# Sigmoid and Silu of the token mixers written with Tanh

**Trace summary.** The page is one execution under the profiler, slowest core; times in us unless marked ns, Lnnn a source line. Parts: engine busy times, 40 slices in busy tenths (PEclk is TensorE's granted clock), DMA queues, the critical chain, the costliest instruction groups (busy, mean ns, idle before and its releaser), DMA issues. The chain is left out here.

```text
span 1955.0 us, 18454 instructions
## 1 busy us (share of the span) xinstructions
PE 1680.3 (86%) x5504; PEld 1020.3 (52%) x5504; DVE 1176.1 (60%) x3005; ACT 786.5 (40%) x2015; POOL 572.2 (29%) x516
## 2 busy tenths in 40 slices
PE   7999989898899798887689998769998787978776
PEld 5558878787555354534367775535553332322222
DVE  2003543211678888886766665677878998545444
ACT  2113233301344444445555553434444455333333
POOL 0000000000244443432434332334444453533331
PEclk9999999999999999988889998889999888999999
DMA  5322212235799999998999999999999999999997
GB/s 209 126 86 73 89 68 105 90 139 191 292 404 421 418 396 421 420 379 304 413 371 418 419 421 421 416 385 414 421 420 408 403 421 404 417 422 422 421 421 298
DMA packets 92948, 644.57 MB, mean 330 GB/s; under 512 B 10288, under 2 KB 11440, under 8 KB 16944
## 3 DMA queue, kind: packets, MB, share of 16 engines
q0 software_dynamic: 73728, 536.90, 67.0%
q1 hardware_dynamic: 18544, 104.39, 13.9%
q10 hardware_dynamic: 576, 2.10, 0.3%
HBM read 641.26 MB, written 2.10 MB: 329 GB/s over the span
## 5 line engine op out<-in xcount | busy, mean ns | idle before, releaser
L569 PE MATMUL wide<-arena,diag 128*128 128x512 f32 x1412 | 700.2, 638 | 186.0 <-ACT diag L795 184.3
L534 POOL DMA_INDIRECT arena<-in_uv,arena x417 | 474.8, 1139 | 1210.4 <-DVE arena L1274 521.0
L1025 DVE CUSTOM_DVE_ANT_0 arena<-arena 128x1024 f32<-128x1024 f32 x417 | 498.2, 1221 | 175.5 <-DMA arena<-in_uv,arena 174.1
L569 PEld LDWEIGHTS wide<-arena,diag 128*128 128x128 f32 x1412 | 271.8, 201 | 549.4 <-ACT diag L795 294.2
L557 PE MATMUL bank<-hT,W 128*128 128x256 f32 (+2 forms) x1600 | 407.1, 410 | 6.9 <-ACT ys L899 4.5
L557 PEld LDWEIGHTS bank<-hT,W 128*128 128x128 f32 x1600 | 309.0, 194 | 112.1 <-issue 75.9
L792 ACT ACTIVATE acts<-acts 128x1 f32<-128x1 f32 x448 | 89.4, 199 | 462.2 <-DVE acts L1025 461.9
L795 ACT ACTIVATE diag<-diag,acts 128x128 f32<-128x128 f32 x448 | 179.9, 402 | 42.0 <-ACT acts L792 0.7
L786 ACT ACTIVATE diag<-cst,arena 128x128 f32<-128x128 f32 x448 | 173.3, 387 | 0.1
L557 PE MATMUL bank<-mx,W 128*128 128x256 f32 x512 | 115.2, 379 | 0.7 <-ACT mx L958 0.7
L557 PEld LDWEIGHTS bank<-mx,W 128*128 128x128 f32 x512 | 97.0, 190 | 25.0 <-issue 13.2
(11 more groups left out here) (171 smaller groups left out, 1545.9 us busy)
## 6 DMA issues: line engine op xcount, KB each, us to landing
W<-in_w_in SPq DMA_DIRECT2D x52, 1024.0 KB, 5.1
W<-in_w_pq SPq DMA_DIRECT2D x16, 1024.0 KB, 8.7
W<-in_w_br SPq DMA_DIRECT2D x24, 512.0 KB, 6.0
W<-in_w_out SPq DMA_DIRECT2D x8, 1024.0 KB, 8.8
arena<-in_uv,arena POOLq DMA_INDIRECT x417, 12.5
W<-in_w_kv SPq DMA_DIRECT2D x4, 1024.0 KB, 13.1
hT<-in_xT SPq DMA_DIRECT2D x4, 512.0 KB, 9.1
arena<-in_x SPq DMA_DIRECT2D x4, 512.0 KB, 9.4
```

Of the source, the lines that this page charges most:

```text
L534: pool.indirect_dma_start(rows_at[spot(g)], None, a["uv"], bass.IndirectOffsetOnAxis(ap=idx[:, t, k:k + 1], axis=0))\
L569: last = mm(wide[:, 512 * c:512 * c + 512], diag[:, s, :], rows_at[s][:, D + 512 * c:D + 512 * c + 512], start=first, stop=False, skip_gro ...
L1025: ve.tensor_tensor_reduce(rows_at[s][:, 0:D], rows_at[s][:, 0:D], h2[:, t, :], 1.0, 0.0, ALU.mult, ALU.add, acts[:, 0, s:s + 1]).then_inc( ...
```

**Timings so far.**

| what | value |
|---|---|
| time, median of 3 runs | 1961.67 us (1957.3 to 1963.83) |
| the profiled execution | 1956.79 us, span 1955.0 us |
| PE busy | 1680.3 us (86%) |
| DVE busy | 1176.1 us (60%) |
| ACT busy | 786.5 us (40%) |
| POOL busy | 572.2 us (29%) |
| DMA moved | 644.57 MB, mean 330 GB/s |
| table loads before Sigmoid of the branches (L937) | 27, 34.6 us |
| table loads before Silu of `hg` (L944) | 8, 10.3 us |
| table loads before Gelu (L792, L803) | 67, 85.9 us |

**Task.**

```python
# token_mixers, h is the normalised input
proj = h @ w_in
hq, hi, hf_fwd, hf_bwd, hg, sb, sc, sh, mq, gates = jnp.split(proj, IN_SPLITS, axis=-1)
q = jax.nn.silu(hq)
o = hgrn2_direction(q, v, hf_fwd, lb[0], False) + hgrn2_direction(q, v, hf_bwd, lb[1], True)
o = o * lax.rsqrt(jnp.mean(o * o, axis=-1, keepdims=True) + EPS)
y_hg = o.reshape(B, S, HG_WIDTH) * hg_norm_g * jax.nn.silu(hg)
...
projected = jnp.einsum('bsnc,ncd->bsnd', branches, w_branch)
gate = jax.nn.sigmoid(gates.reshape(B, S, N_BRANCH, D_MODEL))
merged = jnp.sum(gate * projected, axis=2)
return merged @ w_out
# then x = x + mixers; x = x + peer(RMSNorm(x)): 8 heads, 16 experts each of 16384,
# acts = gelu(h . u[idx]), out = sum(gate * acts * v[idx]); a last RMSNorm
```

**Modification.** Sigmoid(x) is (1 + tanh(x/2)) / 2 and Silu(x) is x (1 + tanh(x/2)) / 2. In the `branch` steps ACT computes Tanh with scale 0.5, and DVE's multiplication by the projected branch adds 1 on the way; `merged` is then twice what it was, and `wout` multiplies by one half as it adds. In the `hg` steps ACT writes Tanh into `ub` and a copy of x into `csb`, DVE makes (1 + tanh) x with one more operation, and the half comes in through the root (scale 4/128, bias 4 eps). The Sigmoid of the forget gates and the Silu of q stay as they are.

```diff
@@ scalar engine, "branch" and "hg"
-                    af(gsb[:, c, :], bank[:, 0:HALF], ACT.Sigmoid).then_inc(A_free, 1)
+                    af(gsb[:, c, :], bank[:, 0:HALF], ACT.Tanh, scale=0.5).then_inc(A_free, 1)
                 elif kind == "hg":
...
                     bank = turn_in(*pieces[0])
-                    af(csb[:, c, 0:HALF], bank[:, 0:HALF], ACT.Silu).then_inc(A_free, 1)
+                    act.wait_ge(y1_done, BC * (f + 1))
+                    af(ub[:, c, 0:HALF], bank[:, 0:HALF], ACT.Tanh, scale=0.5).then_inc(th_done, 1)
+                    af(csb[:, c, 0:HALF], bank[:, 0:HALF], ACT.Copy).then_inc(A_free, 1)
                     bank = turn_in(*pieces[1])
-                    af(gsb[:, c, :], bank[:, 0:HALF], ACT.Sqrt, scale=1.0 / P, bias=eps[:, :]).then_inc(A_free, 1)
+                    af(gsb[:, c, :], bank[:, 0:HALF], ACT.Sqrt, scale=4.0 / P, bias=eps4[:, :]).then_inc(A_free, 1)
@@ vector engine, "branch", "hg_mul" and "wout"
                     if n == BRANCH_ORDER[0]:
-                        ve.tensor_tensor(merged[:, dc, :], gsb[:, c, :], bank[:, 0:HALF], ALU.mult).then_inc(B_free, 1)
+                        ve.scalar_tensor_tensor(out=merged[:, dc, :], in0=gsb[:, c, :], scalar=1.0, in1=bank[:, 0:HALF],
+                                                op0=ALU.add, op1=ALU.mult).then_inc(B_free, 1)
                     else:
-                        link(ve.tensor_tensor(gsb[:, c, :], gsb[:, c, :], bank[:, 0:HALF], ALU.mult))
+                        link(ve.scalar_tensor_tensor(out=gsb[:, c, :], in0=gsb[:, c, :], scalar=1.0, in1=bank[:, 0:HALF],
+                                                     op0=ALU.add, op1=ALU.mult))
                         ve.tensor_tensor(merged[:, dc, :], merged[:, dc, :], gsb[:, c, :], ALU.add).then_inc(B_free, 1)
...
+                    dve.wait_ge(th_done, f * H + h + 1)
+                    link(ve.scalar_tensor_tensor(out=csb[:, c, 0:HALF], in0=ub[:, c, 0:HALF], scalar=1.0,
+                                                 in1=csb[:, c, 0:HALF], op0=ALU.add, op1=ALU.mult))
                     ve.tensor_tensor(y[0][:, h, :], gsb[:, c, :], csb[:, c, 0:HALF], ALU.mult).then_inc(y0_done, 1)
...
-                    ve.tensor_tensor(x2[:, t, cols], x2[:, t, cols], bank[:, 0:WCOLS], ALU.add).then_inc(B_free, 1)
+                    ve.scalar_tensor_tensor(out=x2[:, t, cols], in0=bank[:, 0:WCOLS], scalar=0.5, in1=x2[:, t, cols],
+                                            op0=ALU.mult, op1=ALU.add).then_inc(B_free, 1)
```

More of the change, by code:

```diff
@@ L321, in build @@
         eps = sb("eps", [P, 1])
+        eps4 = sb("eps4", [P, 1])
         keys = sb("keys", [P, HP * NK])
@@ L422, in build @@
         ready, summed = sem("ready"), sem("summed")
+        th_done = sem("th_done")
         top1_done, lb_diff = sem("top1_done"), sem("lb_diff")
@@ L818, in _ @@
                             af(sqm[:, k, :], memT[:, k, :], ACT.Square).then_inc(sq_done, 1)
-                    act.wait_ge(eps_done, 1)
+                    act.wait_ge(eps_done, 2)
                     bank = turn_in(*pieces[0])
@@ L1053, in _ @@
                     ve.memset(eps[:, :], EPS).then_inc(eps_done, 1)
+                    ve.memset(eps4[:, :], 4.0 * EPS).then_inc(eps_done, 1)
                     link(ve.tensor_tensor(lbs[:, 2, :], l0, l1, ALU.max))
```

**Forecast.** Half 0 was taken as bound by PE and ACT taking turns, half 1's branch stage by DMA and PE. About 6 us from half 0 plus 2 from half 1's attention made 8 us less, 1953.5 us; range 1943 to 1962 us.

**Outcome.** The edit hardly moved the run time (-0.49%).

The kernel with the change took 1950.34 us (median of 5 runs, 1949.06 to 1951.94) against 1961.67 us (5 runs, 1957.3 to 1965.59) for the kernel before on the same chip: ratio 0.9951, 95% interval 0.9939 to 0.9962, which is 9.6 us (the medians alone are 11.3 us apart). On another chip it took 1951.94 us against 1960.05: 0.9958 (0.9945 to 0.9971), which is 8.2 us. So it is 8 to 11 us faster. The profiled executions, 1956.79 and 1949.06 us, differ by 7.7.

The account below looks back on a forecast made before the run.

Parts of the forecast that it names:

- That Tanh is served by the tables of Exp and Gelu: All changed steps: Tanh needs no table of its own beside Exp or Gelu; assumed, as no row has a Tanh.
- The strongest way to the slower side: Tanh needs its own table, no load goes, eight heads pay 0.38 us ACT and 0.48 DVE: 1968 us; slower 0.07.
- 3.6 us from the four heads of half 0: Attention heads, half 0: each loses a 1.28 us Silu load, gains a 0.38 us Copy, on the path: 3.6 us.
- 2.6 us from two more loads in half 0: Half 0: the loads at 292.27 us (two filled banks waiting) and 330.24 us (Exp) go, about 1.3 us each.
- 3.6 + 2.6 = 6.2 us: Half 0 before any gather: four heads plus two more loads save 6.2 us, shifting everything after.
- Nothing gained in the branch stage of half 1: Half 1, 1050 to 1150 us: most loads go, two per branch step, but nothing is gained.
- The two walls that were named: Branch stage of half 1: DMA at 1.01 of its time and 420 GB/s, PE busy 96 of 100 us.
- 2 us given back in the attention of half 1: Half 1, 960 to 1010 us: DMA leaves 6.3 us unused; four loads less, 3.6 us net, give back perhaps 2.
- The DVE operation more per head: Each head: one more DVE operation, near 0.48 us, takes some gain back; in half 0 DVE has room.

**Why the prediction was right, and where it was not.**

The forecast was 1953.5 us, 8 us less than before, in a range of 1943 to 1962; measured 1950.34 us, 9.6 us less by the ratio, and 8.2 us less in a second set of runs. The forecast put 6 us into half 0 of the mixers and 2 into half 1. Times inside half 0 are counted below from the first gate, the first Sigmoid or Tanh of a branch step.

**The main cause** is half 0 of the mixers. It runs before the first gather, so what it saves moves the whole stream of gathers. With the change in half 0 alone, 8 table loads fewer of 60, the kernel took 0.9969 of the time of before (0.9960 to 0.9978), 6.1 us; with the change in half 1 alone, where 52 of the 60 loads go, it took 0.9998 (0.9988 to 1.0008). In the traces the first gather came 233.3 to 233.5 us after the first gate wherever half 0 had the change, and 240.0 or 240.1 where it had not: 6.7 us. About half of that, 3.4 us, is not the loads themselves: PE ran its next matmuls at a low clock after two waits for ACT that the change made shorter.

**That Tanh is served by the tables of Exp and Gelu**, assumed without a row, holds: the loads ahead of the gates went from 27 to 1, those ahead of Silu's place from 8 to 0. The strongest way to the slower side, a table for Tanh alone and 7 us more, falls with it.

**"3.6 us from the four heads of half 0"**: right in size, 3.3 us measured with only these four steps changed, wrong in how it comes about. The step that failed is four times (1.28 - 0.38), a load that in every head comes only after the wait for PE. That is so in the third and fourth heads alone. In the first two the load ran while PE still worked: with these steps alone the first root (the Sqrt that ends ACT's part) started 69.8 us after the first gate, exactly as before, and the second head took 0.3 us more. The third gained 1.0 us, near the 0.9 forecast for a head, and the fourth 2.7. Half of the 3.4 us between the first and the last root was PE's clock, which the sum left out: before, a wait of 2.35 us for ACT in the third head was followed by a granted clock of 0.56 and then 0.84 and by 1.7 us of longer matmuls; with the load gone the wait was 1.34 us and the clock stayed at 1.00.

**"2.6 us from two more loads in half 0"**, one that two filled banks wait behind and the one ahead of the first Exp of the heads: 3.1 us, and all of it from the first. PE's wait behind it fell from 2.42 to 0.99 us, by 1.4, as forecast; the 16 matmuls after the wait took 3.69 us instead of 5.38, by 1.7, at a granted clock of 1.00 instead of 0.66. The load ahead of Exp, put at 1.3, gave nothing: without it ACT waited 1.5 us for PE ahead of its next function, and from the start of PE's piece to the first root it took 5.63 us against 5.67.

That 3.6 + 2.6 = 6.2 us came so near to 6.7 is in part luck. Of the eight loads that go in half 0 three gave everything; a load and two heads counted in the sum gave nothing, and the clock, which is not in it, gave 3.4 us.

**"Nothing gained in the branch stage of half 1"**: right; with the change in half 1 alone, 52 loads and 67 us of ACT fewer, the time was 0.9998 (0.9988 to 1.0008). The two walls that were named, DMA at 1.01 of its time and PE busy for 96 of 100 us, both stand. With gathers of 6 KB, DMA off its limit, PE was busy for 50.0 of 50 us with the loads and without, and the stage took 167.2 us without its 48 loads against 170.5, one execution each; with whole rows it took 178.6 to 180.6 against 181.5 to 182.0. The loads had filled time in which ACT otherwise waits for DVE's dot products.

**"2 us given back in the attention of half 1"**: the term that no run bears out. In the first pair of traces the last root of half 1 came 3 us earlier against the first gather, but single executions differ by as much: from the first gather to the first gate of half 1 it took 498.0, 501.7 and 501.9 us in the three traces with Tanh in these heads, and 498.8, 499.0, 499.0 and 501.8 in the four with Silu. Half 1 alone was worth 0.4 us with an interval of 2 us on either side. The whole change measured 9.6 us in one set of runs and 8.2 in the other, its halves 6.1 + 0.4 = 6.5 together; what the difference is stays open. So the forecast of 8 us is met by a total of which the runs explain 6 to 7.

**The DVE operation more per head**, taken as 0.48 us, took 0.43, and lay in DVE's idle time in half 0, but for the last head: there ACT waited 0.3 us for its product, and 2.1 us for PE right after.

**What to carry to other kernels.**

Count table loads by what waits behind them, not by their sum. Here 8 loads in a stretch where PE and ACT hand work to each other were worth 6 us, and 52 in a stretch where PE and DMA are full were worth nothing measurable. Even of the 8 only three counted: those that ran when everything else was ready and PE stood still. Look in the timeline whether a load comes before or behind the wait of its engine, and look at PE's clock after each of PE's own waits. A function that shares its table with its neighbours (Tanh between Exp and Gelu) is worth a copy and a vector operation only in the first kind of stretch. Where a kernel ends in a stream at its limit, look at what stands ahead of the stream's first transfer: here 6.7 us ahead of it moved the end by 6.1, within the noise the same.

**What the hardware showed that was not expected.**

- Short waits of PE cost more than themselves. From 290 us to the last head of half 0, in all nine traces, waits of 2.20 to 3.22 us were followed by matmuls at a granted clock of 0.50 to 0.66 over the next 2.3 to 5 us, at the lower of the two levels (1.2 GHz) or between it and the upper, and waits of 0.99 to 1.34 us were not. A wait of 2.42 us cost 1.7 us more in the 16 matmuls after it, one of 2.35 us another 1.7. The Trainium skill, page "TensorE: Matmul & The Clock Gate", section "HAM oscillation — how this bites in real kernels", tells of gaps of PE that bring the clock back to the lower level; the trace agrees that a gap does, but here shorter gaps than the page's rule names were enough, and the measurement decides.
- A change of tables cost 1.3 us here, not more. In the timeline of ACT before, the load starts 0.02 us after the operation ahead of it ends, and the function that needs it 1.29 us after the load:

```profile
1176.44 0.40 ACT L795 ACTIVATE diag<-diag,acts 128x128 f32<-128x128 f32 x1
1176.86 1.28 ACT L937 ACT_TABLE_LOAD   x1
1178.15 0.38 ACT L937 ACTIVATE gsb<-bank 128x256 f32<-128x256 f32 x1
```

  The Trainium skill, page "ScalarE: Activation LUTs", section "What ACT_TABLE_LOAD costs", has about 1283 ns for the load, which the trace confirms, and about 1380 ns of drain on top; here no such time is seen, and the measurement decides.
- Adding a constant in the same operation was free: the product with a bank in PSUM took 421 ns as a plain multiplication and 421 ns with the addition of 1 in it.
